# Conv projections ahead of the attention projections, the merge in pairs of blocks, and the steps from log-sum-exp to mixing further apart

## What was changed

The `pc` items move ahead of the `pa` items. In `pc` VectorE now only multiplies into `sig_b`; in `pa` it multiplies, adds the `sig_b` of both blocks, and ScalarE and VectorE make `m_hi` and `m_lo` for two blocks in one operation. `out` waits for pairs of blocks. The weight tiles are loaded in the new order of first use, so the pair of `pa` comes behind the four pairs of `pc`.

`LSE_AT` goes from 43 to 42. The transpose of the gate column becomes an item `gate` of its own behind fill 43, with its own copy on VectorE and its own place in SP's sorted list; its destination moves to `c_row`. In fills, the steps stand so (before, after): `lse` made 41, 40; transposed behind 43, 42; `weigh_groups_1` 46, 47; exp 47, 48; `weigh_groups_2` 48, 49; SP's broadcast job 50, 50; `mix` 53 to 55, 54 to 56. The products at the start go from 8 and 8 to 5 and 12.

```diff
-WARM_FIRST, WARM = 8, 8
-LSE_AT = 43
-MIX_AT = [LSE_AT + 10 + g for g in range(3)]
+WARM_FIRST, WARM = 5, 12
+LSE_AT = 42
+GATE_AT = 43
+MIX_AT = [LSE_AT + 12 + g for g in range(3)]
...
+        if f == GATE_AT:
+            seq.append(Item("gate", 0, 0, []))
+    seq += [Item("pc", i, 0, [("pc", i)]) for i in range(KT)]
     seq += [Item("pa", i, 0, [("pa", 0), ("pa", 1)]) for i in range(KT // 2)]
-    seq += [Item("pc", i, 0, [("pc", i)]) for i in range(KT)]
...
-        lse_t, gate_t = k2[0:NATT, 0, 0, 0:P], k2[0:KT, 0, 1, 0:P]
+        lse_t, gate_t = k2[0:NATT, 0, 0, 0:P], c_row[0:KT, 0:P]
...
-                jobs.append((POS["lse", 0, 0] + 1, 5, "gate", 0))
-                jobs.append((FILL_POS[LSE_AT + 7], 5, "groups' weights", 0))
+                jobs.append((POS["gate", 0, 0] + 1, 5, "gate", 0))
+                jobs.append((FILL_POS[LSE_AT + 8], 5, "groups' weights", 0))
...
                         pe.wait_ge(pt_ready, NATT)
+                        mm = nc.tensor.transpose(turn[0:NATT, 0:P], lse[:], const(X_ID, P))
+                    if it.kind == "gate":
                         pe.wait_ge(summed, 3 * KT)
-                        nc.tensor.transpose(turn[0:NATT, 0:P], lse[:], const(X_ID, P))
+                        pe.wait_ge(lse_copied, 1)
                         mm = nc.tensor.transpose(turn[0:KT, P:2 * P], gate_c[:], const(X_ID, P))
...
-                        pe.wait_ge(m_hi_done, k + 1)
+                        pe.wait_ge(m_hi_done, k // 2 + 1)
...
-                    if n == FILL_POS[LSE_AT + 4]:
+                    if n == FILL_POS[LSE_AT + 6]:
                         act.wait_ge(gap_ready, 1)
                         nc.scalar.activation(wt[:], wt[:], ACT.Exp).then_inc(gap_exp, 1)
...
-                    if it.kind == "pc":
+                    if it.kind == "pa":
                         act.wait_ge(m_ready, it.a + 1)
-                        nc.scalar.copy(m_hi[:, it.a], sig_a[:, it.a]).then_inc(m_hi_done, 1)
+                        nc.scalar.copy(m_hi[:, 2 * it.a:2 * it.a + 2], sig_a[:, 2 * it.a:2 * it.a + 2]).then_inc(m_hi_done, 1)
...
-                    if n == FILL_POS[LSE_AT + 3]:
+                    if n == FILL_POS[LSE_AT + 5]:
                         weigh_groups_1()
-                    if n == FILL_POS[LSE_AT + 5]:
+                    if n == FILL_POS[LSE_AT + 7]:
                         weigh_groups_2()
...
+                    if it.kind == "pc":
+                        dve.wait_ge(item_done, n + 1)
+                        dve.wait_ge(sig_ready, 2 * KT)
+                        tt_op(sig_b[:, it.a], src[:, 0:OWN], sig_b[:, it.a], ALU.mult).then_inc(free(n), 1)
                     if it.kind == "pa":
                         dve.wait_ge(item_done, n + 1)
-                        dve.wait_ge(sig_ready, 2 * KT)
-                        rows = sig_a[:, 2 * it.a:2 * it.a + 2].rearrange("p a n -> p (a n)")
+                        rows, conv = (s[:, 2 * it.a:2 * it.a + 2].rearrange("p a n -> p (a n)") for s in (sig_a, sig_b))
                         tt_op(rows, src, rows, ALU.mult).then_inc(pa_gated, 1)
                         dve.wait_ge(pa_gated, it.a + 1)
                         dve.sem_inc(free(n), 1)
-                    if it.kind == "pc":
-                        i = it.a
-                        dve.wait_ge(item_done, n + 1)
-                        tt_op(sig_b[:, i], src[:, 0:OWN], sig_b[:, i], ALU.mult).then_inc(free(n), 1)
-                        dve.wait_ge(free(n), BANK_TURN[n] + 1)
-                        dve.wait_ge(pa_gated, KT // 2)
-                        tt_op(sig_a[:, i], sig_a[:, i], sig_b[:, i], ALU.add).then_inc(m_ready, 1)
-                        if i:
-                            merged_lo(i - 1)
+                        if it.a == 0:
+                            for b in range(NACC):
+                                last = max(m for m in PROJ if SEQ_PE[m].kind == "pc" and BANK_OF[m] == b)
+                                dve.wait_ge(acc_free[b], BANK_TURN[last] + 1)
+                        tt_op(rows, rows, conv, ALU.add).then_inc(m_ready, 1)
+                        if it.a:
+                            merged_lo(it.a - 1)
```

More of the change, by code:

```diff
@@ L197 @@
 NACC = 3
-PROJ = [n for n, it in enumerate(SEQ_PE) if n >= FILL_POS[0] and it.kind not in ("qt", "S", "T", "V", "lse", "out")]
+PROJ = [n for n, it in enumerate(SEQ_PE) if n >= FILL_POS[0] and it.kind not in ("qt", "S", "T", "V", "lse", "gate", "out")]
 BANK_OF = {n: u % NACC for u, n in enumerate(PROJ)}
@@ L924, in _ @@
                             if step == 1:
-                                pe.wait_ge(m_lo_done, k + 1)
+                                pe.wait_ge(m_lo_done, k // 2 + 1)
                             if step == 2:
@@ L1293, in merged_lo @@
                     dve.wait_ge(m_hi_done, i + 1)
-                    tt_op(m_lo[:, i], sig_a[:, i], m_hi[:, i].bitcast(F32), ALU.subtract).then_inc(m_lo_done, 1)
+                    two = slice(2 * i, 2 * i + 2)
+                    tt_op(m_lo[:, two], sig_a[:, two], m_hi[:, two].bitcast(F32), ALU.subtract).then_inc(m_lo_done, 1)
                 for n, it in enumerate(SEQ_PE):
@@ L1413, in _ @@
                         dve.sem_inc(free(n), 1)
-                    if it.kind == "pc":
-                        i = it.a
-                        dve.wait_ge(item_done, n + 1)
-                        tt_op(sig_b[:, i], src[:, 0:OWN], sig_b[:, i], ALU.mult).then_inc(free(n), 1)
-                        dve.wait_ge(free(n), BANK_TURN[n] + 1)
-                        dve.wait_ge(pa_gated, KT // 2)
-                        tt_op(sig_a[:, i], sig_a[:, i], sig_b[:, i], ALU.add).then_inc(m_ready, 1)
-                        if i:
-                            merged_lo(i - 1)
+                        if it.a == 0:
[5 more added lines that the diff above has]
+                            merged_lo(it.a - 1)
                     if n == POS["out", 0, QUARTERS]:
-                        merged_lo(KT - 1)
+                        merged_lo(KT // 2 - 1)
                     for s in splits_after(n):
```

## The program it belongs to

```
h      = x * (1 + scale(c)) + shift(c)
q,k,v | z_attn | u_x,g_b,g_c | z_conv | g_A,g_B = split(h W_in + b_in)
branch A: 12 heads of 64 in 3 groups (window, dilation) = (128,1), (512,4), (2048,16);
          scores + ALiBi, softmax, P V;  per group also the log-sum-exp of the scores
          w = softmax over the 3 groups of the log-sum-exp;  o = sum_g w_g * o_g
          y_A = (o * silu(z_attn)) W_pA
branch B: y_B = (g_b * conv3(g_c * u_x) * silu(z_conv)) W_pB
merge:    m = sigmoid(g_A) * y_A + sigmoid(g_B) * y_B
out:      LayerNorm(alpha * x + gate(c) * (m W_out + b_out))
```

## Where the time went without the edit

| | |
|---|---|
| timed runs | 400.05 us (median of 3, 397.86 to 400.17) |
| profiled execution | 403.35 us; longest span of a core 401.6 us (core 3), shortest 392.3 us (core 4) |
| busy, core 3 | PE 360.5 us (90%), DVE 251.1 (63%), ACT 209.9 (52%), POOL 88.8 (22%) |
| DMA | 84.68 MB, mean 211 GB/s |
| chain that ended last | PE 60%, DMA 15%, DVE 11%, ACT 7%, issue 5% |

### Profiler output for the unedited kernel

How to read it: one execution, slowest core, us unless ns; L and a number is a source line. 1 busy time by engine, 2 the same in 40 slices (tenths; PEclk the granted TensorE clock), 3 DMA queues, 4 the chain that set the end, 5 groups by cost and what they waited for, 6 DMA issues and landing times.

```text
span 401.6 us, 7295 instructions; the slowest of 8 cores (392.3 to 401.6 us)
## 1 busy us (share of the span) xinstructions
PE 360.5 (90%) x2842; PEld 322.2 (80%) x2842; DVE 251.1 (63%) x438; ACT 209.9 (52%) x361; POOL 88.8 (22%) x44
## 2 busy tenths in 40 slices
PE   7699896997898999999889999878999895999991
PEld 6588886986897878887658789768999885999881
DVE  2785866735643156474786346779831888567657
ACT  2465577737634354544664177776844753245521
POOL 0012116004622024224222022122222220003600
PEclk9899999898999999999999999996999998799997
DMA  6999999507989999785642582776882958056002
GB/s 185 330 302 312 316 292 337 184 0 211 272 264 317 277 317 282 264 306 173 232 142 106 164 297 106 211 209 206 177 273 84 334 135 292 12 200 209 2 0 104
DMA packets 23992, 84.68 MB, mean 211 GB/s; under 512 B 2276, under 2 KB 3220, under 8 KB 23832
## 3 DMA queue, kind: packets, MB, share of 16 engines
q1 hardware_dynamic: 23816, 84.17, 66.7%
q10 hardware_dynamic: 144, 0.07, 0.1%
HBM read 83.15 MB, written 1.08 MB: 210 GB/s over the span
## 4 chain that ended last, share of the span: by engine, by line
PE 60%; DMA 15%; DVE 11%; ACT 7%; issue 5%; SPq 1%; DVEq 0%; ACTq 0%
PE acc L604 12%; PE acc L609 11%; PE acc L606 11%; DMA flow<-in_x_t 7%; DMA w_raw<-in_w_all 6%; PE score L707 4%; PE score L931 3%; PE acc L656 2%; PE outp L759 2%; PE acc L885 2%; DMA lse_d<-k 2%; DVE k L1159 1%; PE outp L931 1%; DVE wide L1162 1%; ACT w_hi L953 1%
## 5 line engine op out<-in xcount | busy, mean ns | idle before, releaser
L465 POOL TENSOR_TENSOR w_lo<-w_raw,w_hi 128x1024 fp32r<-128x1024 f32 x31 | 79.3, 2561 | 241.1 <-ACT w_hi L953 241.1
L953 ACT CAST w_hi<-w_raw 128x1024 fp32r<-128x1024 f32 x83 | 86.1, 1047 | 52.2 <-DMA w_raw<-in_w_all 28.1
L465 DVE TENSOR_TENSOR w_lo<-w_raw,w_hi 128x1024 fp32r<-128x1024 f32 x53 | 76.2, 1443 | 47.3 <-ACT w_hi L953 46.7
L604 PE MATMUL acc<-h_hi,w_hi 128*128 128x256 f32 (+2 forms) x432 | 66.6, 298 | 6.6 <-ACTq L1033 3.3
L604 PEld LDWEIGHTS acc<-h_hi,w_hi 128*128 128x128 f32 x432 | 56.9, 193 | 16.8 <-issue 11.2
L606 PE MATMUL acc<-h_lo,w_hi 128*128 128x256 f32 (+2 forms) x432 | 63.3, 291 | 0.0
L609 PE MATMUL acc<-h_hi,w_lo 128*128 128x256 f32 (+2 forms) x432 | 62.4, 288 | 1.0 <-DVE w_lo L465 1.0
L606 PEld LDWEIGHTS acc<-h_lo,w_hi 128*128 128x128 f32 x432 | 58.4, 197 | 0.0
L609 PEld LDWEIGHTS acc<-h_hi,w_lo 128*128 128x128 f32 x432 | 57.4, 194 | 1.2 <-DVE w_lo L465 1.2
L959 ACT ACTIVATE prob<-prob,neg_m 128x128 f32<-128x128 f32 (+2 forms) x24 | 10.9, 456 | 49.8 <-DVE neg_m L1239 49.8
L593 POOL CAST h_lo<-lr 128x384 fp32r<-128x384 f32 x8 | 9.1, 1133 | 51.4 <-DVE lr L1159 51.4
(11 more groups left out here) (199 smaller groups left out, 609.1 us busy)
## 6 DMA issues: line engine op xcount, KB each, us to landing
w_raw<-in_w_all SPq DMA_DIRECT2D x40, 1024.0 KB, 8.0
flow<-in_x_t SPq DMA_DIRECT2D x16, 512.0 KB, 6.9
flow<-in_x SPq DMA_DIRECT2D x16, 512.0 KB, 6.4
wide<-in_w_ada_t SPq DMA_DIRECT2D x12, 512.0 KB, 10.5
flow<-in_w_ada_t SPq DMA_DIRECT2D x12, 512.0 KB, 6.0
w_raw<-in_w_all SPq DMA_DIRECT2D x8, 512.0 KB, 9.6
xr<-in_xt_ext SPq DMA_DIRECT2D x8, 384.0 KB, 7.3
wide<-in_x_own SPq DMA_DIRECT2D x1, 1024.0 KB, 10.8
```

The source lines that it names most:

```text
L465: tt_op(raw_tile(t, w_lo), raw_tile(t, w_raw), hi_tile(t).bitcast(F32), ALU.subtract).then_inc(done, 1)
L604: nc.tensor.matmul(to, w[0](k), x[0](k), start=(first and k == 0), stop=False, skip_group_check=True)
L953: nc.scalar.copy(hi_tile(t), raw_tile(t, w_raw)).then_inc(hi_done, 1)
```

## Expected

TensorE waits and low clock between fill 42 and the outputs were taken as the bound. Slowest core 401.6 less 10.3, plus 2.5 for a new conv 3 wait, gives 393.8; 400.05 - 7.8 = 392.3, range 389.6 to 397.5.

## Timing with the edit

New time over old: 0.9888, so faster.

In shared runs the changed kernel took 396.00 us (median of 10, 393.71 to 397.27), the kernel before 400.14 (median of 10, 397.86 to 401.77): a ratio of 0.9888, interval 0.986 to 0.9915, 4.1 us by the medians. The forecast was 392.3, in a range of 389.6 to 397.5: faster, as expected, but by little more than half of the 7.8 us. All ratios are to the kernel before, run beside; they leave out executions in which the cores of one die ran at a lower clock than the rest.

The account below looks back on a forecast made before the run.

Parts of the forecast that it names:

- the swap: VectorE, fills 48 and 49: bias update and its gate_in wait now precede weigh_groups_2, delaying broadcast weights; VectorE waits at mix(0).
- The slower side: Rival: gate row late, holding up weighing and mixing; loss of 10.3 back if it lands at t 24.9; chance 0.05.
- a gate row at t 10: Skill-page estimate for the gate DMAs, 2 us write and 3.2 us row; the forecast did not use it.
- the first rival: No new wait anywhere; core 1 last at 392.6, so 391.0, with the start 389.6; chance 0.25.
- 49.2: Time t, counted from the end of fill 42, at which conv 3 could start without waiting: 40.6 + 8.6.
- core 3's loss of 10.3: TensorE time lost on core 3 between fill 42 and the first output matmul, 10.3 us, taken as removed.
- the new wait: TensorE at conv 3, for conv 0's bank: 0 on core 1, 3.2 us on core 3; middle cost 2.5 with clock.
- the full wait at conv 3: Rival: slowest core waits in full at conv 3; 394.8 to 396.2, with the tail's 1 us 397.2; chance 0.16.
- I price it at 0, up to 1: Merging two blocks at a time: output 7's low half there by 18.3, due at 19.4; cost 0, up to 1 us.
- a rival of 1 to 2 us at 0.06: The merge binds: outputs wait 1 to 2 us for low halves, total 393.5 to 394.5; chance 0.06.
- the forecast's sum for core 3 (21.4 + 4.9 + 5.2): VectorE on core 3: gate row lands at t 21.4, bias update takes 4.9 us, weigh_groups_2 5.2.
- the 1.8: Extra TensorE time from low clock after a conv 3 wait of 3.2 us: 1.8; nothing for waits under 1.2.

Follow-up runs that it names:

- the steps alone: Changed kernel with attention again before conv projections, block-by-block merge and 8 and 8 start products; ratio 1.01 to the kernel before.

## Looking back

### Why the prediction held, and where it missed

**The mechanism.** No wait ahead of the attention projections and 5.76 us for them; the log-sum-exp's write 0.77 us behind its transpose; the update ahead of `weigh_groups_2`, which the diff does not name; VectorE idle 2.9 to 5.1 us at `mix(0)`; the only wait from fill 43 to the outputs at conv 3. All as forecast; the experiments tie the gain to the order and the wait at conv 3 to the swap. The slower side did not come: the gate row was asked for at 307.29, and with the 4.2 of its group it lands at t 18.6, ahead of VectorE, which is there at 312.62, t 19.7. On this core, from the issue of a small write to that of the first read that waits for it, 6.68 us pass for the log-sum-exp and 4.96 for the gate, both right behind a weight pair. In the kernel before no weight pair stands directly ahead of the gate's write, and there it is 1.3 to 3.0 on the sixteen cores of two executions, against 4.4 to 6.2 in the changed kernel. That the pair makes the difference is likely, but no run here moves it alone. The Trainium skill's page "DMA: Bandwidth & Descriptors", section "Anatomy of one DMA", gives the figures from which the forecast had estimated 2 us for a small write and a gate row at t 10, for transfers that GpSimd issues. For these, which SP issues, the estimate is near the gate's write in the kernel before and far under both in the changed one. A gate row at t 10 alone would not have put core 3 under the first rival: its other terms give 19.5 + 4.9 + 5.2 + 10.9 + 10.0 = 50.5, still 1.3 behind 49.2.

**Missed: the sum.** "The slowest core goes from 401.6 to 393.8" took core 3's loss of 10.3, the largest in one execution whose time of 403.35 lay above all ten timed runs, for what the slowest core usually loses, and only the new wait was halved. A core loses 6.3 in the mean (16 cores of two executions); in three of the four profiled executions of the two kernels the core that ended last was the one that reached t = 0 last, and those starts spread over 6 to 10 us. With the measured terms: 6.3 of loss removed, 0.8 of new wait, 1.2 of tail, 4.3 gained. The forecast had 10.3, 2.5 and 0. That 396.0 lies inside the range is partly luck: the upper end stood for the full wait at conv 3, which did not come, and the new wait, sized too large, took back part of a loss sized too large.

**Missed: the merge.** "I price it at 0, up to 1" followed output 7's low half and found 1.1 us to spare. The one that is late is output 5's, due after the 48 matmuls of outputs 0 to 3 and five more. Every core waits 0.95 to 0.97 for it, and the tail is 1.2 longer. That the outputs wait for low halves was named as a sign of being wrong, and as a rival of 1 to 2 us at 0.06. The slow `merged_lo` of the last pair had no term at all: the forecast slowed only a split.

**Half missed: conv 3.** The broadcast took 9.3 on core 2 (324.44 to 333.70), as forecast from core 1. But update and weighing took 5.8 and 6.1 there (312.62 to 324.44), in place of 4.9 and at most 5.2: each ran into one of GpSimd's low halves. GpSimd and the weighing's like products on core 2 (these as ns min/median/max):

```profile
314.32 3.04 POOL L469 TENSOR_TENSOR w_lo<-w_raw,w_hi 128x1024 fp32r<-128x1024 f32 x1 [8.20 <-ACT w_hi L959]
321.00 2.40 POOL L469 TENSOR_TENSOR w_lo<-w_raw,w_hi 128x1024 fp32r<-128x1024 f32 x1 [3.63 <-ACT w_hi L959]
```

```profile
L1165 DVE TENSOR_TENSOR k<-k x5: 404/406/2645, 318.4 to 323.9; 4x256 f32<-4x256 f32 x5
```

The forecast had read the update's two slow operations as 2.28 each. That is a mean: in the trace of the kernel before they take 3.43 and 1.21, one behind GpSimd and one free, so half the overlap did not mean half the price. The weights leave at t 31.5, which is the forecast's sum for core 3 (21.4 + 4.9 + 5.2), but by another route: no late gate row, and two operations that stand longer. From there to `mix(0)` it is 7.6 to 9.8 on the eight cores, against 9.3 and 10.9, and from `mix(0)` to conv 3 on core 2 9.85, against 10.0.

So waits came to five of eight cores, 0.47 to 1.88, where the forecast had 0 on core 1 and 3.2 on core 3. And the clock did not fall behind them: core 7 after the longest, which cost 0.26 beyond its own length:

```profile
340.49:343.40 2.91, 2.91 (x24) 2.91 (x25) 2.91 (x5) 1.20 (x2) 0.00 (x0) 1.00 0.16 63
```

No wait at conv 3 came near 3.2, so the 1.8 that the forecast put behind such a wait stays untested there.

### What to carry over

Where many cores run the same program, take the loss of a stretch from all cores and, if there can be, from more than one execution; the worst core of one profile mixes a bad draw in with the cause. When work of one engine is moved, follow every operation queued behind it to the moment it is due, not only the last, and look up what GpSimd runs beside it then. A hunk that spreads a chain out can be worth nothing once the order has made the chain's end unimportant, and can be a loss without it.

### What was not expected of the hardware

**VectorE behind GpSimd.** Each slow VectorE operation here ends some 0.3 to 1.1 us after a GpSimd operation that was already under way, that is nearly its own time later: 370.69 + 2.90 = 373.59 behind GpSimd's end at 373.04; 373.51 + 3.42 = 376.93 behind 375.85; the weighing's product of 2.64, 0.41 alone, 0.28 behind 323.40. It is no even slowing, it is standing until the other is done. It goes the other way round too: GpSimd's operation at 314.32, which begins while VectorE is in the update, takes 3.04 in place of 2.40. In the attention stage of the changed kernel, core 2, GpSimd's half begins at 359.43 and ends at 361.83:

```profile
359.43 2.40 POOL L469 TENSOR_TENSOR w_lo<-w_raw,w_hi 128x1024 fp32r<-128x1024 f32 x1 [3.35 <-ACT w_hi L959]
```

```profile
359.69 0.69 DVE L1165 TENSOR_TENSOR wide<-acc,wide 128x512 f32<-128x512 f32 x1 [1.02 <-PE acc L613]
360.62 1.75 DVE L1165 TENSOR_TENSOR wide<-wide 128x512 f32<-128x512 f32 x1 [0.24 <-DVEq L1425]
362.30 0.68 DVE L1165 TENSOR_TENSOR wide<-acc,wide 128x512 f32<-128x512 f32 x1
363.12 0.69 DVE L1165 TENSOR_TENSOR wide<-wide 128x512 f32<-128x512 f32 x1
```

The product that reads one operand from PSUM (`acc`) takes 0.69 beside it; the sum with both operands in SBUF takes 1.75 and ends 0.54 behind it, against 0.69 alone. The Trainium skill says so on the page "SBUF — State Buffer", section "Who interferes with whom": a VectorE instruction with two inputs in SBUF and a GpSimd instruction that reads SBUF share a port, which the one that starts first holds for its whole length. The trace agrees. By it the small product of 1.9 us in the earlier trace rows was a wait for GpSimd too (it ends at 320.14, 0.28 behind GpSimd's operation of 317.46 to 319.86), and the 2.90 could have been foreseen.

**The clock behind a wait.** No conv 3 wait up to 1.95 us cost more than its own length and 0.26; behind the 1.88 the granted clock was 1.00. The waits of 2.70 to 4.84 ahead of the attention projections in the kernel before (two executions) cost 1.3 to 2.7 us more between them and the outputs, and those of 6.62 to 8.40 in the kernel with the steps alone 1.4 to 2.6: 1.4 behind 7.55, 2.4 behind 8.40. The clock was 0.50 behind the 4.84 and 0.68 over the stretch behind the 8.40. Among these waits, what the low clock takes does not grow with the wait.
